# Gate and MLP-up units with one 512-column product for both halves of the split activations, in pairs of banks, and the last gathered row added by VectorE

## The diff under test

In the 8 gate units of each layer and in `up` units 4 to 15, `xa_hi` and `xa_lo` lie in one tile, and one matmul streams both (2 x 256 columns) against `w_hi`; a second one streams `xa_hi` against `w_lo`. Each column half then has a bank of its own, so a unit takes two banks, and VectorE adds the two halves of a bank as it empties it. For `up` VectorE also does the squared ReLU, in place of ScalarE's Square. The waits on empty banks are set to the new pairs. In the last stage TensorE adds `x_res` of the second tile into PSUM at the start of its sum, and the last row (the 256th) is multiplied and added by VectorE, without a diagonal.

```diff
-        xa_hi, xa_lo = sb("xa_hi", [P, KT, SEQ], F32R), sb("xa_lo", [P, KT, SEQ], F32R)
+        xa, xb = (sb(name, [P, 2, KT, SEQ], F32R) for name in ("xa", "xb"))
+        xa_hi, xa_lo, xb_hi, xb_lo = xa[:, 0], xa[:, 1], xb[:, 0], xb[:, 1]
...
+        def unit_wide(banks, s, x2, key, between=lambda: None):
+
+            h, lw = whi(s, "F"), wlo(s, "F")
+            for n_ in range(2):
+                if n_ == 1:
+                    between()
+                for k in range(8):
+                    col_ = slice(n_ * P, (n_ + 1) * P)
+                    nc.tensor.matmul(banks[n_], h[:, k, col_], x2[:, :, k, :], start=k == 0, stop=False)
+                    m = nc.tensor.matmul(banks[n_][:, 0:SEQ], lw[:, k, col_], x2[:, 0, k, :], start=False, stop=k == 7)
+            m.then_inc(S["unit_done"], mark("unit_done", key))
...
+            BANKS["ga", i] = BANKS["gb", i] = acc[2:4] if i % 2 == 0 else acc[0:2]
...
-            BANKS["up", i] = [att[i % 2]] if i >= 2 else [acc[2], acc[3]]
+            BANKS["up", i] = [acc[2], acc[3]] if i < 2 else [att[i % 2]] if i < 4 else att[2 * (i % 2):2 * (i % 2) + 2]
...
-                  ("ga", 0): [("mo", 1)], ("ga", 2): [("mo", 3)]}
+                  ("ga", 0): [("mo", 1)], ("ga", 1): [("mo", 3)]}
+        for i in range(2):
+            BEFORE["ga", 2 + i], BEFORE["gb", i], BEFORE["gb", 2 + i] = [("ga", i)], [("ga", 2 + i)], [("gb", i)]
+            BEFORE["bm", 2 * i] = [("gb", 2 + i)]
...
-            BEFORE["up", i] = [("up", i - 2)]
+            BEFORE["up", i] = [("up", 2), ("up", 3)] if i == 4 else [("up", i - 2)]
...
-                    if kind == "F":
+                    if name in ("ga", "gb") or name == "up" and i >= 4:
+                        unit_wide(b, s, xa, ("u", u), between)
+                    elif kind == "F":
...
-                    nc.vector.tensor_copy(tile[:, 2 * i:2 * i + 2, :], b[0][:].rearrange("p (n t) -> p n t", n=2)).then_inc(
+                    both = acc_banks[:, 2:4, :] if i % 2 == 0 else acc_banks[:, 0:2, :]
+                    nc.vector.tensor_reduce(tile[:, 2 * i:2 * i + 2, :], both.rearrange("p n (c t) -> p n t c", c=2), X, ALU.add).then_inc(
...
+                        both = att_banks[:, 2 * (i % 2):2 * (i % 2) + 2, :]
+                        nc.vector.tensor_reduce(sq[:, i % 2, :].rearrange("p (n t) -> p n t", n=2),
+                                                both.rearrange("p n (c t) -> p n t c", c=2), X, ALU.add).then_inc(
+                            S["emptied_dve"], mark("emptied_dve", (name, i)))
+                        dve.wait_ge(S["emptied_dve"], at("emptied_dve", (name, i)))
+                        nc.vector.scalar_tensor_tensor(sq[:, 2 + i % 2, :], sq[:, i % 2, :], 0.0, sq[:, i % 2, :], ALU.max, ALU.mult).then_inc(
+                            S["ff_relu"], mark("ff_relu", i))
...
+                if n == SLOTS:
+                    for n_ in range(2):
+                        nc.tensor.matmul(row_sums[t][n_][:], ident[:], x_res[:, t, 512 * n_:512 * n_ + 512], start=True, stop=False)
+                    first = False
...
-                    nc.vector.tensor_tensor(x_res[:, 1, half], row_sums[1][n_][:], x_res[:, 1, half], ALU.add).then_inc(
+                    row = rows_ring[PLACE[ITEMS - 1]][:, D + 512 * n_:D + 512 * n_ + 512]
+                    nc.vector.scalar_tensor_tensor(x_res[:, 1, half], row, dots[:, ITEMS - 1:ITEMS], row_sums[1][n_][:], ALU.mult, ALU.add).then_inc(
```

More of the change, by code:

```diff
@@ L109 @@
     "g_sig": "a branch's gate", "y_ready": "the sum of the branches", "y_hi": "its rounded part", "y_lo": "and the rest",
-    "ff_turned": "the first of the MLP's middle, transposed, in PSUM", "ff_sq": "squares of the MLP's middle", "ff_hi": "their rounded part",
+    "ff_turned": "the first of the MLP's middle, transposed, in PSUM", "ff_sq": "squares of the MLP's middle", "ff_relu": "the same, by VectorE", "ff_hi": "their rounded part",
     "ff_lo": "and the rest", "mlp_added": "a part of the MLP is on the residual stream",
@@ L308, in sb @@
             return tile
-        xa_hi, xa_lo = sb("xa_hi", [P, KT, SEQ], F32R), sb("xa_lo", [P, KT, SEQ], F32R)
-        xb_hi, xb_lo = sb("xb_hi", [P, KT, SEQ], F32R), sb("xb_lo", [P, KT, SEQ], F32R)
+        xa, xb = (sb(name, [P, 2, KT, SEQ], F32R) for name in ("xa", "xb"))
+        xa_hi, xa_lo, xb_hi, xb_lo = xa[:, 0], xa[:, 1], xb[:, 0], xb[:, 1]
         w_hi, w_lo = sb("w_hi", [P, RING, UNIT], F32R), sb("w_lo", [P, RING, UNIT], F32R)
@@ L374, in build @@
         o += TT * 256
-        acc = [ctx.enter_context(nc.psum_tensor(f"acc{b}", [P, 512], F32)) for b in range(4)]
-        att = [ctx.enter_context(nc.psum_tensor(f"att{b}", [P, 512], F32)) for b in range(4)]
+        acc_banks = ctx.enter_context(nc.psum_tensor("acc", [P, 4, 512], F32))
+        acc = [acc_banks[:, b, :] for b in range(4)]
+        att_banks = ctx.enter_context(nc.psum_tensor("att", [P, 4, 512], F32))
+        att = [att_banks[:, b, :] for b in range(4)]
         units, units2 = layer_units(), second_units()
@@ L448, in slot_rows @@
             return [row_over("w_hi", i), row_over("w_lo", i)]
-        rows_ring = slot_rows(q2) + [area("mo", 0, ROW), row_over("xa_hi", 0), row_over("xa_lo", 0)]
+        rows_ring = slot_rows(q2) + [area("mo", 0, ROW), row_over("xa", 0), row_over("xa", 1)]
         rows_ring += [raw[HOME[QUERY0 + h]] for h in range(2, P_HEADS)]
-        rows_ring += slot_rows(q0) + slot_rows(q1) + [row_over("xb_hi", 0), row_over("xb_lo", 0)]
+        rows_ring += slot_rows(q0) + slot_rows(q1) + [row_over("xb", 0), row_over("xb", 1)]
         assert len(rows_ring) == PLACES
@@ L703, in build @@
             BANKS["aq", i] = [acc[i]]
-            for name in ("ga", "gb", "bm", "ba"):
+            for name in ("bm", "ba"):
                 BANKS[name, i] = [acc[(2 + i) % 4]]
+            BANKS["ga", i] = BANKS["gb", i] = acc[2:4] if i % 2 == 0 else acc[0:2]
             BANKS["mv", i] = [acc[2 * (i // 2)], acc[2 * (i // 2) + 1]]
@@ L717, in build @@
                   ("mo", 0): [("aq", 2), ("aq", 3)], ("mo", 2): [("ak", 0), ("av", 0)],
[1 row of a table removed]
[1 row of a table added]
+        for i in range(2):
+            BEFORE["ga", 2 + i], BEFORE["gb", i], BEFORE["gb", 2 + i] = [("ga", i)], [("ga", 2 + i)], [("gb", i)]
+            BEFORE["bm", 2 * i] = [("gb", 2 + i)]
         for i in range(4):
-            BEFORE["gb", i], BEFORE["bm", i], BEFORE["ba", i] = [("ga", i)], [("gb", i)], [("bm", i)]
+            BEFORE["ba", i] = [("bm", i)]
         BEFORE["wo", 0], BEFORE["wo", 2] = [("ba", 0), ("ba", 1)], [("ba", 2), ("ba", 3)]
@@ L1000, in take @@
                     k0 = 4 * (i // 2 % 2) + 2 * (i % 2)
-                    if i < 2:
-                        act.wait_ge(S["ff_turned"], at("ff_turned", i))
-                    else:
[L1004 to L1008, removed]
+                    if i < 4:
+                        if i < 2:
+                            act.wait_ge(S["ff_turned"], at("ff_turned", i))
+                        else:
+                            act.wait_ge(S["emptied_dve"], at("emptied_dve", (name, i)))
+                        nc.scalar.activation(sq[:, 2 + i % 2, :], sq[:, i % 2, :] if i >= 2 else att[2 + i][:], ACT.Square).then_inc(
+                            S["ff_sq"], mark("ff_sq", i))
+                        act.wait_ge(S["ff_sq"], at("ff_sq", i))
+                    else:
+                        act.wait_ge(S["ff_relu"], at("ff_relu", i))
                         act.wait_ge(S["unit_done"], at("unit_done", ("u", at_unit["down", 2 * (i // 2 - 2) + 1])))
@@ L1282, in take @@
                         dve.wait_ge(S["ff_turned"], at("ff_turned", 1))
-                    elif i >= 4:
+                    elif i in (4, 5):
                         dve.wait_ge(S["ff_sq"], at("ff_sq", i - 2))
-                    nc.vector.tensor_scalar(sq[:, i % 2, :], b[i if i < 2 else 0][:], 0.0, None, ALU.max).then_inc(
-                        S["emptied_dve"], mark("emptied_dve", (name, i)))
+                    if i < 4:
+                        nc.vector.tensor_scalar(sq[:, i % 2, :], b[i if i < 2 else 0][:], 0.0, None, ALU.max).then_inc(
+                            S["emptied_dve"], mark("emptied_dve", (name, i)))
+                    else:
+                        both = att_banks[:, 2 * (i % 2):2 * (i % 2) + 2, :]
+                        nc.vector.tensor_reduce(sq[:, i % 2, :].rearrange("p (n t) -> p n t", n=2),
+                                                both.rearrange("p n (c t) -> p n t c", c=2), X, ALU.add).then_inc(
+                            S["emptied_dve"], mark("emptied_dve", (name, i)))
+                        dve.wait_ge(S["emptied_dve"], at("emptied_dve", (name, i)))
+                        nc.vector.scalar_tensor_tensor(sq[:, 2 + i % 2, :], sq[:, i % 2, :], 0.0, sq[:, i % 2, :], ALU.max, ALU.mult).then_inc(
+                            S["ff_relu"], mark("ff_relu", i))
                     if i >= 2:
@@ L1611, in row_times_coefficient @@
```

(19 more changed lines are left out.)

## The program it belongs to

```python
def first_block(x, ...):
    for l in range(2):
        h = rmsnorm(x, norm_mix_g[l])
        x = x + mixer_block(h, w_in[l], ..., w_branch_m[l], w_branch_a[l], w_out[l])
            # inside: h @ w_in gives q, k, v, gates; y = sigmoid(gate_a) * y_m + sigmoid(gate_b) * y_a
        h = rmsnorm(x, norm_mlp_g[l])
        x = x + relu(h @ w_up[l]) ** 2 @ w_down[l]
    return rmsnorm(x, final_norm_g)

def second_block(x, ...):
    h = x + mixed @ w_mix_out
    h = h + peer_ffn(rmsnorm_2(h, norm2_g), ...)   # sum over 128 rows a token of gelu(x.u) * weight * v
    return rmsnorm_2(h, final_norm_g)
```

## The kernel as it stood

| | |
|---|---|
| median of 3 runs | 1773.9 us (1771.12 to 1774.85) |
| the profiled execution's own time | 1771.29 us |
| its span | 1769.5 us |
| mean granted clock of TensorE | 0.986 |
| PE busy | 1613.6 us (91%), 8800 matmuls |
| PEld (weight loads) busy | 1218.3 us (69%) |
| DVE busy | 1127.1 us (64%) |
| ACT busy | 849.3 us (48%) |
| POOL busy | 355.2 us (20%) |
| chain that ended last, by engine | PE 67%, DMA 20%, DVE 5%, ACT 4%, issue 4%, POOL 1% |
| DMA | 464.51 MB, mean 263 GB/s |

### One profiled run, no edit

One profiled execution on the slowest core, in us unless ns is written; L12 is line 12 of the kernel. 1 busy time (PEld: TensorE's weight loads), 2 busy tenths in 40 slices (PEclk: granted clock), 3 DMA queues, 4 the chain that ended last, 5 costly groups with the idle time before them and its releaser, 6 DMA issues.

```text
span 1769.5 us, 22582 instructions
## 1 busy us (share of the span) xinstructions
PE 1613.6 (91%) x8800; PEld 1218.3 (69%) x8800; DVE 1127.1 (64%) x1993; ACT 849.3 (48%) x1578; POOL 355.2 (20%) x368
## 2 busy tenths in 40 slices
PE   6999999999999999999989998899977778778786
PEld 5998998999898999899979997555522222222232
DVE  4747766555665776655555566788667667767744
ACT  4546635444455664444445544455444444444443
POOL 0100000000020000000050101455544444444430
PEclk9999999999999999999999999899999999999999
DMA  6543354555543355455534364999999999999996
GB/s 249 194 148 143 143 215 145 205 184 187 190 167 136 127 184 210 167 191 190 191 143 144 143 206 175 394 419 421 421 421 421 421 421 421 422 421 421 421 422 255
DMA packets 67067, 464.51 MB, mean 263 GB/s; under 512 B 7441, under 2 KB 9617, under 8 KB 11537
## 3 DMA queue, kind: packets, MB, share of 16 engines
q0 software_dynamic: 36864, 268.45, 36.5%
q1 hardware_dynamic: 29808, 194.29, 30.3%
q10 hardware_dynamic: 288, 0.33, 0.1%
HBM read 462.00 MB, written 1.05 MB: 262 GB/s over the span
## 4 chain that ended last, share of the span: by engine, by line
PE 67%; DMA 20%; DVE 5%; ACT 4%; issue 4%; POOL 1%; SPq 0%; POOLq 0%; ACTq 0%; DVEq 0%
PE acc L541 15%; PE acc L542 15%; PE acc L543 15%; DMA arena<-in_peer_uv,arena 9%; DMA row_w_lo<-in_peer_uv,arena 5%; PE acc L1619 4%; PE acc L1622 4%; PE att L542 3%; PE att L543 3%; PE att L541 3%; DMA row_w_hi<-in_peer_uv,arena 2%; DMA row_xa_hi<-in_peer_uv,arena 2%; DMA row_xb_hi<-in_peer_uv,arena 2%; DVE w_lo L537 1%; ACT w_hi L530 1%
## 5 line engine op out<-in xcount | busy, mean ns | idle before, releaser
L537 DVE TENSOR_TENSOR w_lo<-arena,w_hi 128x2048 fp32r<-128x2048 f32 x176 | 404.1, 2299 | 202.5 <-ACT w_hi L530 202.2
L530 ACT CAST w_hi<-arena 128x2048 fp32r<-128x2048 f32 x176 | 335.3, 1906 | 149.2 <-PE acc L543 137.9
L541 PE MATMUL acc<-xa_hi,w_hi 128*128 128x256 f32 x928 | 266.2, 287 | 0.0
L542 PE MATMUL acc<-xa_hi,w_lo 128*128 128x256 f32 x928 | 262.9, 283 | 0.0
L543 PE MATMUL acc<-xa_lo,w_hi 128*128 128x256 f32 x928 | 262.9, 283 | 0.0
L1740 ACT ACTIVATE arena<-arena 128x1 f32<-128x1 f32 x256 | 51.8, 203 | 311.8 <-DVE arena L2021 142.8
L2021 DVE SCALAR_TENSOR_TENSOR arena<-arena 128x1024 f32<-128x1024 f32 x114 | 139.3, 1223 | 83.8 <-DMA arena<-in_peer_uv,arena 83.8
L541 PEld LDWEIGHTS acc<-xa_hi,w_hi 128*128 128x128 f32 x928 | 178.0, 192 | 4.0 <-issue 3.1
L542 PEld LDWEIGHTS acc<-xa_hi,w_lo 128*128 128x128 f32 x928 | 178.0, 192 | 0.2
L543 PEld LDWEIGHTS acc<-xa_lo,w_hi 128*128 128x128 f32 x928 | 178.0, 192 | 0.0
L1619 PE MATMUL acc<-arena,gate_raw 128*128 128x512 f32 x228 | 125.0, 630 | 51.7 <-ACT gate_raw L1748 51.5
(11 more groups left out here) (295 smaller groups left out, 3357.7 us busy)
## 6 DMA issues: line engine op xcount, KB each, us to landing
arena<-in_units SPq DMA_DIRECT2D x176, 1024.0 KB, 4.8
arena<-in_bias SPq DMA_DIRECT2D x1, 2048.0 KB, 9.2
arena<-in_peer_uv,arena POOLq DMA_INDIRECT x114, 37.1
x_res<-in_x SPq DMA_DIRECT2D x2, 512.0 KB, 4.2
arena<-in_norm_mix_g SPq DMA_DIRECT2D x2, 512.0 KB, 6.5
arena<-in_norm_mlp_g SPq DMA_DIRECT2D x2, 512.0 KB, 6.5
arena<-in_norm_g SPq DMA_DIRECT2D x2, 512.0 KB, 5.8
arena<-in_final_norm_g SPq DMA_DIRECT2D x2, 512.0 KB, 5.8
```

The source lines that it names most:

```text
L530: nc.scalar.copy(w_hi[:, s, :], raw[HOME[g]]).then_inc(S["hi_ready"], 1)
L537: nc.vector.tensor_tensor(w_lo[:, s, :], raw[HOME[g]], w_hi[:, s, :].bitcast(F32), ALU.subtract).then_inc(S["lo_ready"], 1)
L541: nc.tensor.matmul(out_, lh, rh, start=first, stop=False)
L542: nc.tensor.matmul(out_, ll, rh, start=False, stop=False)
```

## A guess before measuring

The prediction took TensorE as the limit in the gate stage and MLP, and the gathers in the last stage. From 1773.9 us it took 113 for matmuls, added 3 for waits and took 1 for the tail: 1663 us, range 1655 to 1676.

## Measured

Change in run time: -0.34%.

The changed kernel takes 1767.28 us (median of 13 runs, 1766.03 to 1769.36), the kernel before, on the same chips, 1773.57 us (13 runs, 1770.3 to 1775.65). The ratio is 0.9966 with a 95% interval of 0.9959 to 0.9974: 6.3 us faster, where 113 us of matmuls had been expected to go.

What follows compares the result with a forecast made beforehand.

Steps and rivals of the forecast that it cites:

- 113 us of matmuls: Gate and up units, both layers: one wide and one narrow matmul replace three passes, saving 176 ns in each of 640 steps.
- the price of a matmul: Gate and up units: profile durations taken as cost, 850 ns for three passes before, 391 + 283 = 674 ns after.
- The lengths of units: Gate and up units: each unit was said still to last 10.8 us after the change.
- The slack claimed for the emptying: VectorE's emptying grows from 683 ns to perhaps 1.2 us, at no cost, as banks are wanted again only a unit later.
- The 3 us allowed for new waits: Both layers together: 3 us added for new waits, with less cover for the attention's softmax and transposes.
- That all of TensorE's saving would reach the end: Gate stage and MLP: TensorE is the limit, so its saving comes off the end unless another engine becomes late.
- the 23 us a layer of the forecast: Gate stage: it was to shrink by some 23 us of 115, while VectorE's 76 us and ScalarE's 69 us stay.
- The tail: End of the last stage: the last row by VectorE removes a diagonal and a pair of matmuls, about 1 us.
- The named way to fail: Wide matmuls: two-piece operand streams no faster than two matmuls, 567 ns a step instead of 391; 1777 us; slower given 0.02.

## Review

### Why the prediction was wrong

**The main cause.** The forecast was 1663 us (1655 to 1676), 110 us faster; measured were 1767.28 against 1773.57 us, 6.3 us faster. The step that failed is the price of a matmul. The prediction took the profile's duration for it (284, 283 and 283 ns for the three narrow passes, 391 for a wide one) and read the 176 ns between a new step of 391 + 283 and an old one of 850 as weight loads saved. But matmuls overlap: three narrow passes started 119.9 ns apart and lasted 283. What counts is the distance of the starts. Three passes took 360 ns and the new pair, wide and narrow, 353 ns, so a step saves 6.9 ns and not 176, and 640 steps 4.4 us at most, not 113. Durations and distances grow alike with the columns (by 108 and 107 ns from 256 to 512, about one column per cycle of 2.4 GHz at a granted clock of 1.00). What a duration has beside its columns, about 176 ns, does not show in the distances: the following matmuls run in it. By this estimate only about 13 ns a matmul are really fixed (120 less 107, 227 less 213).

The profile before had the warning. By the durations, 12 `up` units of 48 passes of 283 ns make 163 us and the 12 `down` units between them, 24 passes of 390 ns each, 112 us, together 275 us, and they stand in a stage of 183 us. A sum of durations above the wall clock shows that instructions overlap. The Trainium skill ("Perfetto Trace Analysis", Identifying the Most-Contended Engine) says that the busy share of matmuls is no good measure of how close a kernel is to its roofline, because they are pipelined; this trace agrees that they are, with 275 us of durations in a stage of 183. The Trainium skill ("TensorE: Matmul & The Clock Gate", Back-to-back issue gap) puts the distance of isolated matmuls of N columns at N/2.4 + 2.5 ns; the estimate by that formula is 109 ns for 256 columns and 216 for 512, and measured were 120 and 227, each with a new stationary block. The same section gives a sustained 131 ns for 512 columns; that was not seen, and the measured 227 ns decides.

**That it was the join and not something taken back.** With each wide matmul issued as two narrow ones, and the pairs of banks, VectorE's sums and the new tail kept, the kernel took 1771.75 us, 4.5 us above the changed one; had the join been worth 113 us it would have been over 100 us above. Its MLP stage took the same 183.17 us as in the kernel before.

**What a narrow pass pays for.** Leaving out the narrow pass with the weights' rest (the kernel took 1715.18 us) took 128 ns a step off the MLP stage (182.04 to 157.45 us over 192 steps), load and all, not 283. Streaming only half of that pass (1760.63 us) took 12 ns a step off instead of the 53 ns of its columns. So there is a floor under the distance, about 111 ns at 128 columns in the second block, and a pass of 256 columns with its 120 ns lies just above it: joining two such passes frees almost nothing. That the floor is the weight load fits these numbers and is not shown.

**The lengths of units** came from the same durations: a wide unit was said to last 10.8 us and lasts 5.65 us (half of 11.29). The slack claimed for the emptying was therefore half as large. It was still nearly enough: VectorE's sum took 1.215 to 1.221 us, as forecast (1.2). The 3 us allowed for new waits came only in small part, as PE had hardly become faster: the transposes of the softmax weights waited 1.6 us for VectorE in layer 0's gate stage, against 0.9 before. Those 0.7 us are enough to account for that stage giving 0.3 us and not the 0.88 of its 128 steps.

**That all of TensorE's saving would reach the end** was nearly right for the MLP (1.13 of the 1.32 us that 192 steps of 6.9 ns make) and wrong for the gate stage, though it did not decide here. With the narrow pass left out PE waited 10.2 us in that stage of layer 0, and of the 15.4 us that 128 passes of 120 ns were worth only 2.5 arrived. Had the 23 us a layer of the forecast been real, most of them would probably have been lost there too.

**The tail** was right in kind: about 1 us was forecast for taking a diagonal and two matmuls out, the traces show 1.7 us (12.3 to 10.6 us from the last dot product to the end). With the old tail put back alone the kernel took 1770.28 us, 3.0 us more than the changed one; of these the traces place 1.7. **The named way to fail** (a two-piece operand as slow as two matmuls, 1777 us) missed the mechanism: the wide matmul does run at its columns' rate (227 ns), and two separate ones were nearly as fast already (240).

**What stays open.** The stages account for 2.8 us and the tail for 1.7, 4.5 of the 6.3 us measured (interval 4.6 to 7.3). The gather stage, from its first gather to the last dot product, took between 652.05 and 653.25 us in the six profiles, so about a microsecond of the rest is spread between executions. The median may hold some luck as well: the 13 times of the kernel before lie in two groups (six at 1770.3 to 1771.6 us, seven at 1773.6 to 1775.7), and so do the 13 of the changed one (seven at 1766.0 to 1767.3, six at 1768.0 to 1769.4). The medians of the lower groups differ by 4.8 us, those of the upper ones by 6.1. The lower clock from 79 to 86 us, worth 3 us, would make such groups, but not enough executions were profiled to show it. Open is also why a mixed step takes 353 ns, when a wide and a narrow matmul among their own kind take 227 + 120 = 347.

### What to carry to other kernels

Price TensorE's work by the distance between the starts of successive matmuls in a full stretch of the timeline, never by their mean durations, and first check that durations times counts fit into the stage. Joining two passes over one stationary block is worth a few nanoseconds (about 7 here) when each pass already streams 256 columns. For passes of 128 columns it should be worth more: two in a row take about 222 ns, one of 256 columns 120. That is an estimate from the distances of 111 and 120 ns; no run joined such passes. And before a saving on the bounding engine is summed over a stage, ask what the next chain there needs: in the gate stage the softmax took over after a few microseconds were taken off.

### What the runs showed of the hardware

- With a new 128 x 128 stationary block for each, matmuls of fp32r (the rounded float32 into which the operands are split) follow each other at 120 ns for 256 columns and 227 ns for 512; in the second block, products with 128 columns of the same kind start 111 ns apart. From 256 to 128 columns the distance hardly falls. The timeline of the kernel before (PE, one `down` unit and the second block):

```profile
331.14 0.39 PE L541 MATMUL acc<-w_hi,xb_hi 128*128 128x512 f32 x1
331.37 0.39 PE L542 MATMUL acc<-w_hi,xb_lo 128*128 128x512 f32 x1
...
1088.86 0.28 PE L541 MATMUL acc<-xb_hi,w_hi 128*128 128x128 f32 x1
1088.97 0.28 PE L542 MATMUL acc<-xb_hi,w_lo 128*128 128x128 f32 x1
```

- The weight load of 0.19 us by the profile also starts every 0.12 us, under matmuls that use all 128 rows. Weight loads in the kernel before (timeline, PEld):

```profile
332.50 0.19 PEld L542 LDWEIGHTS att<-xa_hi,w_lo 128*128 128x128 f32 x1
332.62 0.19 PEld L543 LDWEIGHTS att<-xa_lo,w_hi 128*128 128x128 f32 x1
```

- A moving operand in two pieces of 256 columns, 8 KB apart, cost nothing that these traces resolve: wide matmuls in a row start 227 ns apart, like those with an operand in a single piece.
- The granted clock can differ between executions that do the same work up to there. From 79 to 86 us it lay at 1.00 in the profile of the kernel before and at its lower level in that of the changed one (0.51). In both PE had just done small products over 4 of the 128 rows, from 76 to 79 us. Passes of 256 columns then started 0.21 us apart and not 0.12, and everything behind came about 3 us later. Differences of stages were safe from it, the spans were not.
